# A two-block transformer kernel on one core: three first steps on unsplit weights, the beginning's sums taken off GpSimd, softplus read from PSUM, GpSimd's half of the low part

## The chip, the cores and the metric

One core of one Trainium2 chip runs the whole program. The metric is the device time of an execution in microseconds, as the median of several runs. TensorE is the matmul engine, VectorE, ScalarE and GpSimd the others that compute, SyncE issues all the loads.

## What is computed

Two transformer blocks follow one another on 256 tokens of width 1024, in fp32. Only the start of the first and one detail of the second matter here:

```
mod = silu(c) @ w_ada + b_ada                     # shift, scale, gate
u   = rms_norm(x, ln1) * (1 + scale1) + shift1
xbc = silu(causal_conv4(u @ w_in[xbc]) + bias)    # 4096 columns
dt  = softplus(u @ w_in[dt] + dt_bias)            # 32 heads
...                                               # scan, gates, MLP
log_f = log_sigmoid(h @ w_in_2[fg] + b_f)         # second block, 8 heads
```

A product of two fp32 matrices is made either as one fp32 matmul (two instructions, here called unsplit), or in three passes over rounded halves: high x high, high x low, low x high (split).

## The kernel before, in words

The work is a list of steps, made by `plan()`. A step is one tile of weights, 1024 x 256 as a rule (1 MB), which makes two blocks (nb 0 and 1) of 128 output columns by 256 tokens. Steps 0 to 15 are `xbc`, the convolution stage; then come `cc`, `cx`, `cb`, the gates and the rest. Every engine runs its own program over the same list, and semaphores tie them.

For a split step ScalarE makes the high part of the weights (`split_hi`, line 739), VectorE the low part, raw minus high (`split_lo`, 1434). For the steps in `TAILS` (4 to 17) VectorE makes only the first five of eight k-tiles and GpSimd the other three (`split_tail`, 668). TensorE then runs 48 matmuls (`product_part`, 1169). The raw weights go through a ring of three buffers (`NRAW`), the halves through three more (`NHL`).

The first `NAT` = 2 steps are unsplit (`first_part`, 1132): they read the raw weights and the fp32 input `uf`. Step 0 has a buffer of its own, `first_w`.

The beginning: SyncE loads c as a broadcast to all partitions (512 KB), all parameters (372 KB), x (1 MB), then modulation tiles 0 to 7 (1 MB each) with steps 0, 1 and 2 among them (step 0 behind tile 3, step 1 behind tile 5, step 2 behind tile 7), then step 3. The stream list sets this order. ScalarE applies silu to c, squares x, and takes the root of the sum of squares (767 to 777). TensorE sums the squares (1095) and fills time with `keep_busy` (1117), 16 matmuls ahead of the first product and three after each of five pairs. VectorE multiplies each modulation tile with c (`early_ada`, 1492), two products a tile. GpSimd multiplies x with the root (659); ScalarE scales and shifts it twice, to the rounded high part `uh` (848) and to `uf` (849); GpSimd subtracts them to the low part `ul` (633).

In the convolution stage ScalarE starts each block from PSUM (940), VectorE adds three taps (1641), ScalarE applies silu (992) and frees the buffer. Two buffers (`cv`) take turns, and three banks (acc0 to acc2) with a few spare ones. The dt product (1379) stands behind step 3, its transposes (1385) behind step 5's first block; VectorE adds the bias (1655), and softplus is made by ScalarE (824 to 827) and VectorE (1474 to 1483) behind step 5. The sums over dt (1351 to 1354) stand in step 8. The forget gate `fg` in the second block goes the same way (1632, the same softplus, sums at 1402).

A matmul in a stage waits for its inputs and for its bank; `free` holds for each bank which semaphore says that it was read.

Of the kernel before, what the change touches and what calls it, by code (L numbers as in the profile page):

```python
# [16 lines left out]
F32 = mybir.dt.float32  # L17
# [28 lines left out]
NAT = 2  # L46
# [20 lines left out]
def plan():  # L67
# [62 lines left out]
    for n, s in enumerate(steps):  # L130
        if s.k:
            s.banks = steps[n - 1].banks
            continue
        s.banks = []
        for nb in range(NB):
# [6 lines left out]
        if s.group == 3:  # L142
            spare[n + 1], spare[n + 2] = [None, "M0"], ["M1", "M2"]
# [24 lines left out]
def param_rows(w):  # L168
# [18 lines left out]
    rows[1, at:at + 1] = w["diff_norm_g_2"]  # L187
    rows[2] = w["ssm_conv_w"].reshape(P, P)
# [5 lines left out]
def build(nc, a, out):  # L194
# [11 lines left out]
    SOFT_AT = X0 + 5  # L206
    CUM_AT = SOFT_AT + 3
    TAIL_KT, TAILS = 5, range(X0 + 4, X0 + 18)
# [24 lines left out]
    for k, kind in enumerate(("up", "gt")):  # L233
        for m in range(2):
# [20 lines left out]
    stream = [("ada", 0), ("ada", 1), ("ada", 2), ("ada", 3), ("step", 0), ("ada", 4), ("ada", 5), ("step", 1),  # L255
              ("ada", 6), ("ada", 7), ("step", 2), ("step", 3), ("dt", 0)]
    for n in range(4, NS):
# [6 lines left out]
    with ExitStack() as ctx, ExitStack() as programs:  # L264
# [135 lines left out]
        ssm_w = par[:, 2, :]  # L400

# [22 lines left out]
        def raw_of(n):  # L424
            if n == 0:
                return first_w[:, :, :]
            return raw[:, (n - 1) % NRAW, 0:steps[n].kts, 0:steps[n].cols]

        def raw_name(n):

            return f"raw_in{(n - 1) % NRAW}" if n else "first_in"

        def wait_raw(eng, n):

            eng.wait_ge(S(raw_name(n)), 16 * ((n - 1) // NRAW + 1) if n else 16)
# [56 lines left out]

        def split_late(n):
# [34 lines left out]
        def _(sp):  # L528
            sp.dma_start(cact[:, :], a["c_rows"][0:1, :].to_broadcast([P, D])).then_inc(S("c_in"), 16)
            sp.dma_start(par_all[:, :], a["params"]).then_inc(S("par_in"), 16)  # L530
            sp.dma_start(xT[:, :, :], a["x"].rearrange("p (k t) -> p k t", t=T)).then_inc(S("x_in"), 16)
            for item in stream:
                kind, n = item
                if kind == "c2":
                    sp.wait_ge(S("col_sum"), C2COL)
                    sp.dma_start(cact[:, :], a["c_rows"][1:2, :].to_broadcast([P, D])).then_inc(S("c2_in"), 16)
                    continue
                if kind == "col":
                    if n >= 2:
                        sp.wait_ge(S("col_sum"), n - 1)  # L540
                    sp.dma_start(colw[:, n % 2, :], a["ada_cols"][n]).then_inc(S(f"col_in{n % 2}"), 16)
# [13 lines left out]
                elif n - NRAW >= 1:  # L555
# [11 lines left out]
        def _(pool):  # L567
# [88 lines left out]
            pool.wait_ge(S("xroot"), 1)  # L656
            pool.wait_ge(S("ada_sum"), NB)
# [74 lines left out]
        def _(act):  # L732
# [20 lines left out]
            def x_square(n, b):  # L753

                if n == 0:
                    act.wait_ge(S("x_in"), 16)
# [74 lines left out]
            act.wait_ge(S("par_in"), 16)  # L831
            act.wait_ge(S("c_in"), 16)
            act.activation(cact[:, :], cact[:, :], ACT.Silu).then_inc(S("cact"), 1)
            log_exp_table()
            for i in range(KB):
                x_square(0, i)
            x_root(0)
            act.activation(nega[:, :], hb[:, 1, :], ACT.Exp).then_inc(S("nega"), 1)
            act.wait_ge(S("lam_dots"), 1)
            act.activation(small[:, 4:6], small[:, 2:4], ACT.Exp).then_inc(S("lam_exp"), 1)  # L840
            for b in range(KB):
                if b == KB - 1:
                    split_hi(2)
                act.wait_ge(S("f_ready"), U1 + b + 1)
                act.wait_ge(S("gain0"), b + 1)
                act.wait_ge(S("ada_sum"), NB * (b + 1))
# [49 lines left out]
            for n in range(NS):  # L896
                s = steps[n]
                if 3 <= n < NS - 2 and not split_late(n) and n not in LATE:
# [20 lines left out]
                for nb in range(NB):  # L919
# [15 lines left out]
                    if s.kind == "xbc":  # L935
                        i = NB * s.j + nb
                        fb = (i + 16) % 32
                        if i >= 2:
                            act.wait_ge(S("silu_done"), i - 1)
                        act.activation(cv[:, i % 2, :], ps, ACT.Identity, bias=ssm_b[:, fb:fb + 1],  # L940
# [46 lines left out]
                    if X0 <= n and NB * (n - X0) + nb - 1 in range(32):  # L987
# [4 lines left out]
                        act.activation(dst, cv[:, i % 2, :], ACT.Silu).then_inc(S("silu_done"), 1)  # L992
# [29 lines left out]
                    if split_late(n):  # L1022
                        attn_slot(NB * (n - I0) + nb)
                    if n == I0 and nb == 0:
# [3 lines left out]
                    if n < 2 and nb == 0:  # L1028
                        split_hi(n + 3)
                    if n == 4 and nb == 0:  # L1030
                        act.wait_ge(S("dt_mm"), 1)
                        act.activation(gt[0:HEADS, 0, :], M0[0:HEADS, 0:T], ACT.Copy).then_inc(S("dt_t"), 1)
                    if n == FG + 1 and nb == 0:
                        act.wait_ge(S("acc_ready"), steps[FG].g + NB)
                        act.activation(cv[0:8, 0, :], BANK[steps[FG].banks[0]][0:8, 0:T], ACT.Copy).then_inc(S("fg_t"), 1)
# [4 lines left out]
                    if n == CUM_AT and nb == 0:  # L1040
                        act.wait_ge(S("ac_done"), 1)
                        act.activation(cum_t[0:2 * HEADS, 0:T], M3[0:2 * HEADS, T:2 * T], ACT.Copy).then_inc(S("cum_hi"), 1)
                if n == SOFT_AT:
                    log1p_exp_parts(dtr[:, 1:6, :], dtr[:, 0, :], 0)
                if n == FG + 2:
                    log1p_exp_parts(fgr[:, 1:6, :], fgr[:, 0, :], 1)
# [22 lines left out]
        def _(pe):  # L1069
# [44 lines left out]
            def keep_busy(count):  # L1114

                for _ in range(count):
                    pe.matmul(M1[:, 0:T], ones[:, :], tri[:, :], start=True, stop=True)  # L1117

            x_sum(0)
            pe.wait_ge(S("pc"), N_CONST)  # L1120
            keep_busy(16)

            def first_part(n, nb, i):
# [7 lines left out]
                pe.wait_ge(S("act_hi"), i + 1)  # L1131
# [53 lines left out]
            def products(n, nb):  # L1185
# [16 lines left out]
                if size > 1 and nb == 0:  # L1202
                    if size == 3:
                        for i in range(6):
                            first_part(0, 0, i)
                            first_part(0, 1, i)
                            if i < 5:
                                keep_busy(3)
                        for i in range(6):
                            first_part(1, 0, i)  # L1210
                            first_part(1, 1, i)
                        for i in range(6, KB):
                            for m, b in ((0, 0), (0, 1), (1, 0), (1, 1)):
                                first_part(m, b, i)
                    order = [(m, b, i) for i in range(KB) for m in range(n + NAT * (size == 3), n + size) for b in range(NB)]
# [123 lines left out]
            for n in range(NS):  # L1339
                s = steps[n]  # L1340
                for nb in range(NB):
# [3 lines left out]
                    if n == CUM_AT and nb == 0:  # L1345
                        pe.wait_ge(S("dta_done"), 1)
                        take("M3")
                        for t in range(TT):
                            o = M3[:, t * HEADS:(t + 1) * HEADS]
# [490 lines left out]
```

## Time and profile before

| what | value |
|---|---|
| median of 3 runs | 916.72 us (916.63 to 918.53) |
| profiled execution | 919.89 us |
| its span, first to last instruction | 918.2 us |
| TensorE busy | 890.8 us (97%) |
| VectorE, ScalarE, GpSimd busy | 666.1, 543.2, 317.3 us |
| mean granted clock of TensorE | 0.996 |

The profile is one execution. All times in rows are microseconds from the start of its span. Engines are written PE (TensorE), PEld (its weight loads), DVE (VectorE), ACT (ScalarE), POOL (GpSimd) and SPq (SyncE's queue). An L number is a line of the kernel. A row of a timeline has start, duration, engine, line, operation, output<-inputs, shape and count; in brackets stands the idle time ahead of it and who ended it. An fp32 matmul is two instructions.

### The profile page before, as it was taken

The page shows a single profiled execution, that of the slowest core. Times are in us where ns is not written, and L with a number is a line of the kernel's source. Part 1 is how long each engine was busy: PE and PEld are TensorE (multiplying, and loading weights), DVE is VectorE, ACT ScalarE, POOL GpSimd, SP SyncE. Part 2 cuts the span into 40 slices and gives each one's busy share as a digit, 9 for nine tenths or more (in the row PEclk, how much of TensorE's full clock was granted, in tenths as well). Part 3 has the DMA queues.
Part 4 walks back from the last instruction along what each step waited for, and adds up shares of the span by engine and source line. Part 5 has one row for each costly group of instructions (what it writes and reads, how often), then busy time and mean ns, then how long its engine had stood idle before and what let it go on. Part 6 is the DMA issues. An engine that isn't in the chain of part 4 may idle for free.

```text
span 918.2 us, 17872 instructions
## 1 busy us (share of the span) xinstructions
PE 890.8 (97%) x7390; PEld 859.1 (94%) x7390; DVE 666.1 (73%) x878; ACT 543.2 (59%) x844; POOL 317.3 (35%) x280
## 2 busy tenths in 40 slices
PE   5999999999999999999999999989999989999998
PEld 4899999999999999999999999978888989999998
DVE  5988887887776868768888767677985587755442
ACT  4577556456877864477556444566787765444431
POOL 5723223444377811176654111120003652112100
PEclk9999999999999999999999999998999999999999
DMA  8755556666686679853988887423333449754560
GB/s 364 294 213 183 184 185 229 229 230 241 229 312 229 259 267 307 296 180 138 329 296 283 308 313 284 162 93 129 116 128 131 142 160 328 276 201 173 176 226 24
DMA packets 36113, 203.03 MB, mean 221 GB/s; under 512 B 4928, under 2 KB 6080, under 8 KB 17216
## 3 DMA queue, kind: packets, MB, share of 16 engines
q1 hardware_dynamic: 36032, 201.89, 61.2%
q8 instruction: 58, 0.95, 0.4%
q14 instruction: 23, 0.19, 0.1%
HBM read 200.82 MB, written 1.05 MB: 220 GB/s over the span
## 4 chain that ended last, share of the span: by engine, by line
PE 73%; issue 13%; DVE 5%; POOL 4%; ACT 4%; DMA 1%; SPq 0%; POOLq 0%; ACTq 0%; DVEq 0%
PE acc L1169 62%; ACT w_hi L739 2%; PE m L1117 1%; POOL rt L627 1%; PE acc L1132 1%; POOL ul L633 1%; DVE w_lo L1434 1%; DMA xT<-in_x 1%; PE m L1252 1%; PE m L1095 1%; DVE fr L1458 1%; POOL maps L683 1%; DMA raw<-in_tiles 1%; PE m L1169 1%; POOL ycl L633 0%
## 5 line engine op out<-in xcount | busy, mean ns | idle before, releaser
L1434 DVE TENSOR_TENSOR w_lo<-raw,w_hi 128x2048 fp32r<-128x2048 f32 (+1 forms) x141 | 313.3, 2223 | 130.5 <-ACT w_hi L739 130.3
L1169 PE MATMUL acc<-uh,w_hi 128*128 128x256 f32 x1320 | 374.1, 283 | 4.3 <-POOL ul L633 2.1
L1169 PE MATMUL acc<-ul,w_hi 128*128 128x256 f32 x1320 | 366.9, 278 | 0.0
L1169 PE MATMUL acc<-uh,w_lo 128*128 128x256 f32 x1320 | 366.8, 278 | 0.0
L739 ACT ACTIVATE w_hi<-raw 128x2048 fp32r<-128x2048 f32 x141 | 266.2, 1888 | 76.9 <-PE acc L1169 76.2
L1169 PEld LDWEIGHTS acc<-uh,w_hi 128*128 128x128 f32 x1320 | 249.6, 189 | 11.4 <-issue 4.7
L1169 PEld LDWEIGHTS acc<-ul,w_hi 128*128 128x128 f32 x1320 | 249.2, 189 | 0.4 <-issue 0.2
L1169 PEld LDWEIGHTS acc<-uh,w_lo 128*128 128x128 f32 x1320 | 248.9, 189 | 0.0
L1169 PE MATMUL acc<-hidh,w_hi 128*128 128x256 f32 x432 | 119.2, 276 | 0.0
L1169 PE MATMUL acc<-hidl,w_hi 128*128 128x256 f32 x432 | 119.2, 276 | 0.0
L1169 PE MATMUL acc<-hidh,w_lo 128*128 128x256 f32 x432 | 119.2, 276 | 0.0
L1805 DVE CUSTOM_DVE_ANT_0 colw<-colw,cact,par_all 128x1024 f32<-128x1024 f32 x80 | 117.8, 1480 | 0.0
L633 POOL TENSOR_TENSOR hidl<-fr,hidh 128x256 fp32r<-128x256 f32 x54 | 73.6, 1365 | 116.1 <-ACT hidh L748 116.1
L1169 PEld LDWEIGHTS acc<-hidh,w_hi 128*128 128x128 f32 x432 | 81.1, 188 | 0.0
L1169 PEld LDWEIGHTS acc<-hidh,w_lo 128*128 128x128 f32 x432 | 81.1, 188 | 0.0
L1169 PEld LDWEIGHTS acc<-hidl,w_hi 128*128 128x128 f32 x432 | 81.1, 188 | 0.0
L1641 DVE SCALAR_TENSOR_TENSOR cv<-acc,par_all,cv 128x255 f32<-128x255 f32 (+2 forms) x87 | 41.4, 481 | 10.4 <-ACT cv L940 8.3
L668 POOL TENSOR_TENSOR w_lo<-raw,w_hi 128x768 fp32r<-128x768 f32 x14 | 25.9, 1854 | 65.0 <-DVE w_lo L1434 65.0
L633 POOL TENSOR_TENSOR ycl<-fr,ych 128x256 fp32r<-128x256 f32 x16 | 19.2, 1198 | 80.5 <-ACT ych L748 80.5
L627 POOL TENSOR_TENSOR rt<-rt,sq 128x256 f32<-128x256 f32 x20 | 23.2, 1173 | 55.9 <-ACT sq L767 55.9
L748 ACT ACTIVATE hidh<-fr 128x256 fp32r<-128x256 f32 x54 | 22.2, 411 | 34.1 <-DVE fr L1720 27.0
L1169 PE MATMUL acc<-ych,w_hi 128*128 128x256 f32 x128 | 36.1, 282 | 0.9 <-POOL ycl L633 0.9
(373 smaller groups left out, 1604.8 us busy)
## 6 DMA issues: line engine op xcount, KB each, us to landing
raw<-in_tiles SPq DMA_DIRECT2D x137, 1024.0 KB, 5.7
colw<-in_ada_cols SPq DMA_DIRECT2D x80, 512.0 KB, 5.5
ada_w<-in_ada_tiles SPq DMA_DIRECT2D x8, 1024.0 KB, 16.9
raw<-in_rest SPq DMA_DIRECT2D x4, 768.0 KB, 4.8
cact<-in_c_rows SPq DMA_DIRECT2D x2, 512.0 KB, 4.3
xT<-in_x SPq DMA_DIRECT2D x1, 1024.0 KB, 7.2
first_w<-in_tiles SPq DMA_DIRECT2D x1, 1024.0 KB, 16.8
out<-xT SPq DMA_DIRECT2D x8, 128.0 KB, 3.9
```

Of the source, the lines that this page charges most:

```text
L627: pool.tensor_tensor(rt[:, x, :], first, sq[:, k % 4, :], ALU.add).then_inc(S("sq_added"), 1)
L633: pool.tensor_tensor(lo, uf[:, i, :] if i < YC else fr[:, i % NF, :], hi.bitcast(F32), ALU.subtract).then_inc(S("act_lo"), 1)
L668: pool.tensor_tensor(lo, raw_of(n)[:, TAIL_KT:KB, :], hi.bitcast(F32), ALU.subtract).then_inc(S("lo_tail"), 1)
L683: pool.tensor_tensor(EXS[q % 4], EXS[q % 4], sc[:, q // 4 % 2, :], ALU.mult).then_inc(S("mul_done"), 1)
L739: act.activation(w_hi[:, n % NHL, 0:s.kts, 0:s.cols], raw_of(n), ACT.Copy)\
L748: act.activation(hi, x, ACT.Copy).then_inc(S("act_hi"), 1)
L1095: pe.matmul(M4[:, 0:T], ones[:, :], sq[:, i % 4, :], start=(i == 0), stop=(i == KB - 1))\
L1117: pe.matmul(M1[:, 0:T], ones[:, :], tri[:, :], start=True, stop=True)
L1169: ins = pe.matmul(o, l, r, start=(s.k == 0 and i == 0 and not j), stop=(s.last and i == s.kts - 1 and j == 2))
L1434: dve.tensor_tensor(lo, raw_, hi.bitcast(F32), ALU.subtract).then_inc(S("lo_ready"), 1)
L1641: ins = dve.scalar_tensor_tensor(cv[:, i % 2, o:T], ps[:, 0:T - o], ssm_w[:, 32 * tap + fb:32 * tap + fb + 1], cv[:, i % 2, o:T], ALU.mult ...
L1805: dve.tensor_tensor_reduce(w, w, cact[:, :], 1.0, ada_b[:, c:c + 1], ALU.mult, ALU.add, mod[:, c:c + 1]).then_inc(S("col_sum"), 1)
```

## The change

- SyncE loads c into one partition (4 KB), then 128 of the 744 parameter columns, modulation tile 0, x in two halves, the other parameters, and then tiles 1 to 7 with steps 0, 1, 2 among them; step 3 comes behind tile 7, then step 4 and dt. ScalarE applies silu to the one row, TensorE spreads it over the partitions with two matmuls against ones, ScalarE copies the two halves out of PSUM.
- VectorE multiplies x with gain and root in one operation (`scaled`), so GpSimd's eight multiplications go, and ScalarE only adds the shift, first to `uf`, then to `uh`. VectorE makes the low part of inputs 0 to 3 in one operation, GpSimd the others once all inputs are made.
- `NAT` is 3. Step 1's raw weights lie in `colw`, the later column buffer, and the ring starts with step 2. The order of the unsplit matmuls is written out (`HEAD`), with 15 fillers at three places (`HEAD_BUSY`), and other fillers ahead (6 and 8 small ones, then 6).
- The convolution stage has its banks written out, eight at first; its buffers are four (`cv` and two of `fr`).
- dt's product moves to step 4, its low part from VectorE to GpSimd; softplus starts behind step 8 and VectorE's part behind step 9; the sums move to step 12 and to M0; transposes of x start three half-steps later. The bias is added by ScalarE ahead of the transposes, and softplus reads the transposed PSUM directly. One VectorE addition of the bias, the 1 + e and the maximum with zero leave VectorE's chain.
- `TAIL_KT` is 4: GpSimd makes four of eight k-tiles of the low part in the tail steps.

```diff
-NAT = 2
+NAT = 3
+HEAD = ((0, 0), (0, 1), (0, 2), (1, 0), (1, 1), (1, 2), (0, 3), (1, 3), (2, 0), (2, 1), (0, 4), (1, 4), (2, 2),
+        (2, 3), (2, 4), (0, 5), (1, 5), (2, 5), (0, 6), (1, 6), (2, 6), (0, 7), (1, 7), (2, 7))
+HEAD_BUSY = {1: 10, 2: 2, 7: 3}
+CONV_BANKS = ["acc0", "acc1", "acc2", "M0", "M1", "M2", "M3", "M4", "acc0", "acc1", "acc2", "M1", "M2", "M3", "M4", "acc0"] +\
+    (4 * ["acc1", "acc2", "M1", "M2", "acc0"])[0:16]
...
-    SOFT_AT = X0 + 5
-    CUM_AT = SOFT_AT + 3
-    TAIL_KT, TAILS = 5, range(X0 + 4, X0 + 18)
+    DT_AT = X0 + 4
+    SOFT_AT = DT_AT + 4
+    CUM_AT = X0 + 12
+    XT_SLOT = 21
+    N_EARLY = 5
+    N_DVE_LO = 4
+    TAIL_KT, TAILS = 4, range(X0 + 4, X0 + 18)
...
-    stream = [("ada", 0), ("ada", 1), ("ada", 2), ("ada", 3), ("step", 0), ("ada", 4), ("ada", 5), ("step", 1),
-              ("ada", 6), ("ada", 7), ("step", 2), ("step", 3), ("dt", 0)]
+    stream = [("ada", 0), ("x", 0), ("x", 1), ("par", 0), ("ada", 1), ("step", 0), ("ada", 2), ("ada", 3), ("step", 1),
+              ("ada", 4), ("step", 2), ("ada", 5), ("ada", 6), ("ada", 7), ("step", 3), ("step", 4), ("dt", 0)]
...
+        def conv_buf(i):
+
+            return cv[:, i % 2, :] if i % 4 < 2 else fr[:, i % 2, :]
...
-            sp.dma_start(cact[:, :], a["c_rows"][0:1, :].to_broadcast([P, D])).then_inc(S("c_in"), 16)
+            sp.dma_start(cact[0:1, :], a["c_rows"][0:1, :]).then_inc(S("c_in"), 16)
...
-            for b in range(KB):
-                pool.tensor_tensor(uf[:, b, :], xT[:, b, :], rt[:, 0, :], ALU.mult).then_inc(S("f_ready"), 1)
-                if b:
-                    lo_part(U1 + b - 1)
-            lo_part(U1 + KB - 1)
+            pool.wait_ge(S("f_ready"), KB)
+            pool.wait_ge(S("act_lo"), N_DVE_LO)
+            for b in range(N_DVE_LO, KB):
+                lo_part(U1 + b)
+            pool.wait_ge(S("dt_hi"), 1)
+            pool.tensor_tensor(dt_lo[:, :, :], dt_raw[:, :, :], dt_hi[:, :, :].bitcast(F32), ALU.subtract).then_inc(S("dt_lo"), 1)
...
-            def log1p_exp_parts(w, z, k):
-
-                act.wait_ge(S(("dt_z", "fg_z")[k]), 1)
+            def log1p_exp_parts(w, z, relu, k, sign):
+
+                act.wait_ge(S(("dt_tr", "fg_tr")[k]), 1)
                 link(act.activation(w[:, 0, :], z, ACT.Abs))
-                act.activation(w[:, 1, :], w[:, 0, :], ACT.Exp, scale=-1.0).then_inc(S("sp_e"), 1)
+                act.activation(relu, z, ACT.Relu, scale=sign).then_inc(S(("dt_z", "fg_z")[k]), 1)
+                if k == 0:
+                    log_exp_table()
+                link(act.activation(w[:, 1, :], w[:, 0, :], ACT.Exp, scale=-1.0))
+                act.activation(w[:, 2, :], w[:, 1, :], ACT.Identity, bias=ones[:, 0:1]).then_inc(S("sp_w"), 1)
                 act.wait_ge(S("sp_w"), k + 1)
                 act.activation(w[:, 3, :], w[:, 2, :], ACT.Ln).then_inc(S("sp_ln"), 1)
...
-                act.activation(hi, uf[:, b, :], ACT.Identity, bias=SH[0][:, b:b + 1], scale=gain[:, 0, b:b + 1])
-                act.activation(uf[:, b, :], uf[:, b, :], ACT.Identity, bias=SH[0][:, b:b + 1], scale=gain[:, 0, b:b + 1])\
-                   .then_inc(S("act_hi"), 1)
+                act.activation(uf[:, b, :], fr[:, b % NF, :], ACT.Identity, bias=SH[0][:, b:b + 1]).then_inc(S("uf_ready"), 1)
+                act.activation(hi, fr[:, b % NF, :], ACT.Identity, bias=SH[0][:, b:b + 1]).then_inc(S("act_hi"), 1)
...
+            pe.wait_ge(S("pc"), 2)
+            warm(6)
+            pe.wait_ge(S("c_silu"), 1)
+            for half, bank in enumerate((M2, M3)):
+                pe.matmul(bank[:, :], ones[0:1, :], cact[0:1, half * D // 2:(half + 1) * D // 2], start=True, stop=True)\
+                  .then_inc(S("c_spread"), 1)
+            free["M2"] = free["M3"] = ("cact", 1)
+            warm(8)
             x_sum(0)
             pe.wait_ge(S("pc"), N_CONST)
-            keep_busy(16)
+            take("M3")
+            keep_busy(6, M3[:, 0:T])
...
-                        for i in range(6):
-                            first_part(0, 0, i)
-                            first_part(0, 1, i)
-                            if i < 5:
-                                keep_busy(3)
-                        for i in range(6):
-                            first_part(1, 0, i)
-                            first_part(1, 1, i)
-                        for i in range(6, KB):
-                            for m, b in ((0, 0), (0, 1), (1, 0), (1, 1)):
+                        for at, (m, i) in enumerate(HEAD):
+                            for b in range(NB):
                                 first_part(m, b, i)
+                            keep_busy(HEAD_BUSY.get(at, 0), M3[:, 0:T])
...
+                if n == 0:
+                    dve.wait_ge(S("xroot"), 1)
+                if n >= NF:
+                    dve.wait_ge(S("act_hi"), n - NF + 1)
+                dve.wait_ge(S("gain0"), n + 1)
+                dve.scalar_tensor_tensor(fr[:, n % NF, :], xT[:, n, :], gain[:, 0, n:n + 1], rt[:, 0, :], ALU.mult, ALU.mult)\
+                   .then_inc(S("f_ready"), 1)
```

## Rows read from the trace of the kernel before

**Rows 1.** Waits of TensorE in the whole run: us in total, times, longest.
```profile
PE m L1095 <- ACT sq L767: 9.5, 1, 9.5
...
PE acc L1169 <- DVE cv L1641: 1.5, 1, 1.5
...
PE m L1402 <- DVE dta L1776: 0.7, 1, 0.7
...
PE m L1379 <- DVE dt_lo L1649: 0.4, 1, 0.4
```

**Rows 2.** Timeline of TensorE in the first 49 us.
```profile
9.52 6.65 PE L1095 MATMUL m<-sq,ones 128*128 128x256 f32 x16 [9.52 <-ACT sq L767]
16.00 7.07 PE L1117 MATMUL m<-tri,ones 128*128 128x256 f32 x32
22.91 1.03 PE L1132 MATMUL acc<-uf,first_w 128*128 128x256 f32 x4
...
43.01 0.47 PE L1169 MATMUL m<-uh,w_hi 128*128 128x256 f32 x1
...
48.65 0.28 PE L1169 MATMUL acc<-uh,w_hi 128*128 128x256 f32 x1
```

**Rows 3.** Busy time by stretch: one us of the sums; clock, DMA, GB/s last.
```profile
9.50:10.50 1.00, 0.98 (x2) 0.82 (x3) 0.00 (x0) 0.79 (x3) 0.00 (x0) 1.00 1.01 426
```

**Rows 4.** VectorE: tile view of the modulation products (ns min/median/max), and its timeline.
```profile
L1492 DVE CUSTOM_DVE_ANT_0 ada_w<-ada_w,cact,par_all x16: 1275/1736/1841, 11.6 to 37.4; 128x1024 f32<-128x1024 f32 x16
...
6.47 0.23 DVE L1499 TENSOR_TENSOR par_all<-par_all 128x64 f32<-128x64 f32 x1 [6.47 <-DMA par_all<-in_params]
...
7.81 0.37 DVE L1508 COPY dsk<-par_all 64x16 f32<-64x16 f32 x2
...
39.72 2.29 DVE L1434 TENSOR_TENSOR w_lo<-raw,w_hi 128x2048 fp32r<-128x2048 f32 x1 [0.48 <-ACT w_hi L739]
...
142.33 0.48 DVE L1676 SCALAR_TENSOR_TENSOR cv<-stg,par_all,cv 128x256 f32<-128x256 f32 x1
```

**Rows 5.** Timeline of GpSimd: two low parts of inputs, one tail of weights.
```profile
20.05 0.73 POOL L633 TENSOR_TENSOR ul<-uf,uh 128x256 fp32r<-128x256 f32 x1
...
22.40 1.71 POOL L633 TENSOR_TENSOR ul<-uf,uh 128x256 fp32r<-128x256 f32 x1
...
52.47 1.85 POOL L668 TENSOR_TENSOR w_lo<-raw,w_hi 128x768 fp32r<-128x768 f32 x1 [9.87 <-DVE w_lo L1434]
```

**Rows 6.** Timeline of ScalarE: silu, root, shift, split, table load.
```profile
6.47 1.06 ACT L833 ACTIVATE cact<-cact 128x1024 f32<-128x1024 f32 x1 [4.16 <-DMA par_all<-in_params]
...
16.71 0.42 ACT L777 ACTIVATE rt<-rt 128x256 f32<-128x256 f32 x1
...
18.95 0.59 ACT L849 ACTIVATE uf<-uf,mod,gain 128x256 f32<-128x256 f32 x1
...
37.77 1.91 ACT L739 ACTIVATE w_hi<-raw 128x2048 fp32r<-128x2048 f32 x1 [0.36 <-DMA raw<-in_tiles]
...
72.08 1.28 ACT L825 ACT_TABLE_LOAD   x1
```

**Rows 7.** Loads: KB each and us to landing, for single issues at 2.19 and 9.43.
```profile
raw<-in_rest SPq DMA_DIRECT2D x1, 32.0 KB, 3.4
...
ada_w<-in_ada_tiles SPq DMA_DIRECT2D x1, 1024.0 KB, 9.2
...
raw<-in_tiles SPq DMA_DIRECT2D x1, 1024.0 KB, 28.3
```

**Rows 8.** Timeline: the wide form on TensorE and on ScalarE.
```profile
637.47 1.02 PE L1369 MATMUL m<-sq,blk 128*128 128x512 f32 x2
...
631.18 0.69 ACT L776 ACTIVATE rt<-m,eps 128x512 f32<-128x512 f32 x1
```

More of the change, by code:

```diff
@@ L134, in plan @@
         s.banks = []
+        if s.kind == "xbc":
+            s.banks = CONV_BANKS[NB * n:NB * n + NB]
+            turn = 2
+            continue
         for nb in range(NB):
@@ L187, in param_rows @@
     rows[1, at:at + 1] = w["diff_norm_g_2"]
+    rows[1, at + 1, 0:HEADS] = w["dt_bias"].reshape(-1)
+    rows[1, at + 2, 0:8] = w["b_f_2"].reshape(-1)
     rows[2] = w["ssm_conv_w"].reshape(P, P)
@@ L830, in _ @@
             act.activation(small[:, 9:10], eps[:, 0:1], ACT.Silu)
-            act.wait_ge(S("par_in"), 16)
             act.wait_ge(S("c_in"), 16)
-            act.activation(cact[:, :], cact[:, :], ACT.Silu).then_inc(S("cact"), 1)
+            act.activation(cact[0:1, :], cact[0:1, :], ACT.Silu).then_inc(S("c_silu"), 1)
             log_exp_table()
+            for half, bank in enumerate((M2, M3)):
+                act.wait_ge(S("c_spread"), half + 1)
+                ins = act.activation(cact[:, half * D // 2:(half + 1) * D // 2], bank[:, :], ACT.Copy)
+            ins.then_inc(S("cact"), 1)
             for i in range(KB):
@@ L897, in _ @@
                 s = steps[n]
-                if 3 <= n < NS - 2 and not split_late(n) and n not in LATE:
+                if N_EARLY + 2 <= n < NS - 2 and not split_late(n) and n not in LATE:
                     split_hi(n + 2)
@@ L1023, in _ @@
                         attn_slot(NB * (n - I0) + nb)
+                    if n == FG + 2 and nb == 0:
+                        log1p_exp_parts(fgr[:, 1:6, :], BANK[steps[FG].banks[0]][:, T:T + TT * 8], fgr[:, 0, :], 1, -1.0)
                     if n == I0 and nb == 0:
@@ L1112, in x_sum, with warm, keep_busy @@
                     free["M3"] = ("xroot", ROOT[n])
-            def keep_busy(count):
+            def warm(count):
                 for _ in range(count):
-                    pe.matmul(M1[:, 0:T], ones[:, :], tri[:, :], start=True, stop=True)
+                    pe.matmul(M1[:, 0:P], ones[:, :], ones[:, :], start=True, stop=True)
+            def keep_busy(count, to=M1[:, 0:T]):
+                for _ in range(count):
+                    pe.matmul(to, ones[:, :], tri[:, :], start=True, stop=True)
+            pe.wait_ge(S("pc"), 2)
+            warm(6)
+            pe.wait_ge(S("c_silu"), 1)
+            for half, bank in enumerate((M2, M3)):
+                pe.matmul(bank[:, :], ones[0:1, :], cact[0:1, half * D // 2:(half + 1) * D // 2], start=True, stop=True)\
+                  .then_inc(S("c_spread"), 1)
+            free["M2"] = free["M3"] = ("cact", 1)
+            warm(8)
             x_sum(0)
             pe.wait_ge(S("pc"), N_CONST)
-            keep_busy(16)
+            take("M3")
+            keep_busy(6, M3[:, 0:T])
             def first_part(n, nb, i):
@@ L1373, in _ @@
                         attn_slot(NB * (n - I0) + nb)
-                    if n == 3 and nb == 1:
+                    if n == DT_AT and nb == 1:
                         pe.wait_ge(S("dt_lo"), 1)
@@ L1493, in early_ada, with scaled @@
                                              mod[:, c:c + 1]).then_inc(S("ada_sum"), 1)
+            def scaled(n):
                 dve.wait_ge(S("ada_sum"), NB * n + 1)
@@ L1629, in _ @@
                         dve.tensor_tensor(stg[:, nb, 0:NX], bank[:, 0:NX], mx[:, :], ALU.mult).then_inc(S("late_ready"), 1)
-                    if n == FG + 2 and nb == 0:
-                        dve.wait_ge(S("fg_tr"), 1)
-                        dve.tensor_tensor(fgr[:, 0, :].rearrange("p (t h) -> p t h", h=8),
-                                          BANK[steps[FG].banks[0]][:, T:T + 16].rearrange("p (t h) -> p t h", h=8),
-                                          bf.unsqueeze(1).to_broadcast([P, TT, 8]), ALU.add).then_inc(S("fg_z"), 1)
                     if s.kind == "xbc":
```

159 lines of the change are left out of this document (83 added, 76 removed).

## The prediction

> **What bounds the kernel now.** I read the waits of TensorE over the whole run first, because its stream is what the time is made of; the reader is to see in them how little is left outside the beginning. One wait of 9.5 us stands ahead of the first matmul; the others that the change touches are 1.5 us for a convolution (VectorE still holds the PSUM bank), 0.7 us for the forget gate's sums and 0.4 us for the low part of the dt weights [rows 1]. Then I read TensorE's timeline. Useful work starts with the eight sums of squares at 9.52, filler runs from 16.00, the first product on unsplit weights starts at 22.91, the first split step (step 2) at 43.01 and step 3 at 48.65 [rows 2]. A split step therefore costs 48.65 - 43.01 = 5.64 us. A full-width fp32 matmul costs 6.91 / 16 = 0.43 us (32 instructions from 16.00 to 22.91, two to a matmul), so an unsplit step of 16 costs 6.9 us. Steps 0 and 1 need 13.8 us, yet from 22.91 to 43.01 lie 20.1 us: the rest is filler, because inputs come late.
>
> Why they come late is in VectorE's rows. Its sixteen products for the modulation run from 11.6 to 38.6, with a median of 1.74 us against a minimum of 1.28 [rows 4], and GpSimd's operations in the same stretch take 0.73 or 1.71 us [rows 5]: the two slow each other down. So the beginning is bounded by VectorE and GpSimd in turn, and TensorE is kept warm with filler.
>
> **The change, part by part.** All times below are from the span's start.
>
> *Loads.* The same queue is filled in another order, with the 512 KB broadcast of c replaced by 4 KB, and x and most parameters behind the first modulation tile. Rates come from two landings: the first modulation tile, issued at 2.19, landed 9.2 us later, at 11.4, with 2932 KB up to its end; step 2's, issued at 9.43, landed at 37.7 with 13172 KB [rows 7]. That is 26.3 us for 10 x 1024 KB, or 2.63 us each. After the change: modulation tile 0 (1092 KB) at 6.7, tile 1 (3448 KB) at 12.7, tile 7 (12664 KB) at 36.4, step 3 (13688 KB) at 39.0. Step 4 follows 2.6 us later and is no term.
>
> *c by TensorE.* No row has a 4 KB load; the 32 KB one took 3.4 us [rows 7], which is the upper bound; I take it: c lands at 4.2. Silu 1.06 us [rows 6], to 5.3. Two spreading matmuls of 128x512, 1.02 us each at full pace [rows 8], 2.04 at half, and a copy out of 0.69 [rows 8] after the last: 8.0 at full pace, 10.1 at half. I take 9.5, nearer to half, since the first matmuls of the present kernel also ran at half pace: 6.65 us for 16 instructions, against 7.07 for 32 right behind them [rows 2].
>
> *Sums apart from GpSimd.* VectorE: tile 0 from 9.5, two products of 1.27, to 12.0; eight small operations, 1.7 us (6.47 to 8.18 now [rows 4]), to 13.7; tile 1 has landed, to 16.3; gain and scaled product 0.6 (a 128x256 form takes 0.48 [rows 4]), to 16.9; ScalarE adds the shift in 0.59 [rows 6]: the first input is ready at 17.5. VectorE's later tiles wait for loads, not for GpSimd: tile 7 lands at 36.4, input 7 is scaled at 36.4 + 2.5 + 0.6 = 39.5. GpSimd's multiplications are gone, and so is what they cost VectorE.
>
> *Three unsplit steps.* 48 matmuls of 0.43 are 20.7 us, and 15 fillers stand among them (6.5 us), unconditional. TensorE thus needs 27.2 us from 17.5: it ends at 44.7. Nothing in between is later than its turn: step 1's weights land at 23.2 for 25.3, step 2's at 28.5 for 30.9, input 6 is ready at 37.5 for 39.5. The other bound is the last input: ScalarE splits step 3's high part ahead of it, lands 39.0 + 1.91 [rows 6] = 41.0, + 0.59 = 41.6, and six matmuls (2.6) follow: 44.2. So TensorE itself binds, by half a microsecond. Step 3 starts at 44.7 instead of 48.65: **4.0 us**. Its weights' low part (VectorE, 2.29 [rows 4], from 41.0) is there at 43.3; GpSimd's four last low inputs start at 39.5 and take between 4 x 0.73 and 4 x 1.71 [rows 5], so the last is there between 42.4 and 46.4, and is wanted at 44.7 + 7 x 0.35 = 47.1: hidden by 0.7 us.
>
> *dt.* Its low part goes to GpSimd and its product from step 3 to step 4, behind 5.6 us more of TensorE's work: the 0.4 us wait [rows 1] goes, **0.4 us**. The same 24 matmuls stay.
>
> *Eight banks and four convolution buffers; softplus from the bank.* The 1.5 us wait [rows 1] stands where ScalarE, between two convolutions, does the dt softplus: two table loads of 1.28 [rows 6] and a VectorE add in between. Now the chain needs no VectorE operation in between, is started one stage later than its input, and TensorE has results of at least two more steps to put down first. It goes: **1.5 us**. What is late next is step 4's tail on GpSimd: VectorE's low part of step 3 ends at 43.3, one convolution (three taps of 0.48 [rows 4]) at 44.8, its silu (a 128x256 form, 0.42 [rows 6]) at 45.2, ScalarE's high part of step 4 at 47.1, VectorE's half (2.29 / 2) at 48.3, GpSimd's half (2.47, below) at 50.8; TensorE wants it at 44.7 + 5.64 + 1.4 = 51.7. Covered by 0.9; without the cover the excess is paid once.
>
> *Forget gate.* VectorE loses three small operations of its chain and the wait for ScalarE inside it; the 0.7 us [rows 1] goes: **0.7 us**.
>
> *GpSimd's half.* 768 columns took 1.85 us [rows 5], so 1024 take 1.85 x 4/3 = 2.47; VectorE saves a k-tile, 2.29 / 8 = 0.29, a step. Fourteen steps, and TensorE's list of waits has none on GpSimd's weights: nothing. What hides it is the work on two earlier steps that TensorE has before it wants the tail; without it, up to 14 x 0.6 = 8 us.
>
> *Queues.* SP: step 5's load waits for step 2's end (44.7), lands some 5.5 us later, wanted at 58; the first two columns wait for step 1, long done; the dt load sits behind step 4's. GpSimd's queue: dt's low part stands ahead of the first tail and waits for ScalarE's copy behind its second convolution start; the tail is not held, since VectorE's half comes later still. x transposes three slots later: same instructions, nothing.
>
> **Sum:** 4.0 + 0.4 + 1.5 + 0.7 = 6.6 us. Against the profiled execution's 919.9 us that is 913.3. The median shown is 916.72, 3.2 lower, so the forecast is 916.7 - 6.6 = **910.1 us**.
>
> **A rule to weigh.** The granted clock reads 1.00 while the first sums run at half pace [rows 3], so the pace is the better witness. Half pace is the lower of the two levels, 1.2 against 2.4 GHz, and the engine had done nothing before. The Trainium skill, page "TensorE: Matmul & The Clock Gate", section "Part 1: The HAM clock gate", says that the default is the throttled state and that activity releases it; by that rule the new early bursts with pauses between them may leave the sums of squares slow. That is the first rival.
>
> **Rivals.**
> 1. *Sums of squares still at half pace.* Spreads end at 9.4, eight small fillers at 12.8, sums 6.65 more, to 19.5; root 0.96 (16.17 to 17.13 now [rows 2, 6]), scaling and shift 1.2: first input at 21.6, 4.1 us later, and fixed fillers pass it all on. 914.2 us. For it: today's first 6.65 us. Against: TensorE now has work from the beginning on. Chance 0.14.
> 2. *Loads later.* Step 3's landing is 0.5 us from binding; should the queue lose 2 to 3 us in its many entries, uf 7 is that late: 912.6. Chance 0.10.
> 3. *GpSimd's tail becomes the bound* in the convolution stage, 14 x 0.6 = 7.9 us lost: 918.0 if in full, 914 in half. Against: its cover above. Chance 0.07.
> 4. *Slower:* the lower clock lasts into the unsplit steps, as rival 1 but past the first input, because the unbroken filler right ahead of them shrinks from 16 matmuls to 6. Each matmul then costs 0.43 more. It decides from 20 matmuls on (8.6 us against 6.6 + 1.8); with half of the 48 and 12 fillers it is 15.5: 925.6 us. Against: from 17.5 on TensorE has no pause in my working. Chance 0.05.
>
> **How the numbers follow.** No change in measurable terms is 0.2%, 1.8 us. The forecast has 0.60, rivals 0.14, 0.10, 0.07 and 0.05, the rest (0.04) is a stall that I don't see. Faster: 0.60 + 0.14 + 0.10 + half of rival 3 = 0.87; same 0.06; slower 0.07. The lower end is the full-pace spread (first input at 16.0, 908.6) less 0.8 for smaller waits: 907.8. The upper end takes in rivals 1 and 2: 914.6.
>
> **What would show it.** First unsplit product at 17 to 18 (rival 1: 21 to 22); hardly an idle gap until step 3 at 44 to 45; VectorE's products near 1.28 each; no wait for a convolution near 76 us; no wait of the forget gate's matmuls; no wait of TensorE on GpSimd's low part. A step 3 start beyond 47, or new waits of over 2 us between 45 and 140, would make the prediction wrong.

## The result and the profile after

| what | before | after |
|---|---|---|
| median, runs side by side | 918.24 us (10 runs) | 914.14 us (10 runs, 912.88 to 916.0) |
| ratio, 95% interval | | 0.9956 [0.9948, 0.9965] |
| profiled execution, its span | 919.89, 918.2 us | 913.4, 911.5 us |
| TensorE, VectorE, ScalarE, GpSimd busy | 890.8, 666.1, 543.2, 317.3 us | 893.2, 658.8, 540.0, 311.0 us |

Faster by 4.1 us, where 6.6 was forecast. The forecast time, 910.1, is 4.0 too low: 1.5 of it is the base (the ten runs of before have a median 1.5 above that of the three shown earlier), 2.5 is gain that did not come. The two profiled executions differ by 6.5 us. That looks like the forecast, but it is the luck of one pair, as the windows of the first two experiments show.

The waits of TensorE in the changed kernel, whole run (us in total, times, longest):

```profile
PE m L1331 <- DVE qk L1792: 2.5, 1, 2.5
PE m L1152 <- POOL stg L605: 2.1, 1, 2.1
...
PE m L1308 <- ACT xs L1027: 0.8, 1, 0.8
...
PE m L1343 <- ACT exb L854: 0.2, 1, 0.2
```

The four waits of [rows 1] are gone: 9.5 us for the squares, 1.5 for a convolution, 0.7 for the forget gate, 0.4 for dt's low part. New are 2.1 us ahead of the first matmul, 0.8 us for x ahead of its transposes, and 0.2 us behind the forget gate. The wait for `qk` is not new: the unchanged kernel has it too. The wait at L1343 is not the forget gate's own: the transposes of the attention weights there use the bank that ScalarE's part of softplus has to read first.

TensorE's timeline in the beginning of the changed kernel, which answers to [rows 2]:

```profile
2.14 2.93 PE L1152 MATMUL m<-ones 128*128 128x128 f32 x12 [2.14 <-POOL stg L605]
4.99 3.78 PE L1163 MATMUL m<-cact,ones 1*128 1x512 f32 x4
8.70 3.39 PE L1152 MATMUL m<-ones 128*128 128x128 f32 x16
11.93 3.62 PE L1130 MATMUL m<-sq,ones 128*128 128x256 f32 x16
15.39 2.75 PE L1157 MATMUL m<-tri,ones 128*128 128x256 f32 x12
17.98 1.89 PE L1181 MATMUL acc<-uf,first_w 128*128 128x256 f32 x8
...
44.98 0.47 PE L1218 MATMUL m<-uh,w_hi 128*128 128x256 f32 x1
```

The first unsplit product is at 17.98 instead of 22.91, step 3 at 44.98 instead of 48.65, 3.7 us earlier. From 17.98 to 44.98 are 27.0 us without a pause, the prediction's 27.2. Ahead of it the reader sees where the time goes: six small fillers (12 instructions), the two spreads of c, eight small fillers (16 instructions), and only then the sums of squares. The spreads take 3.78 us for four instructions; in another execution of the same kernel they take 2.10 (below).

VectorE in the changed kernel, its timeline, against [rows 4]:

```profile
9.59 1.28 DVE L1531 CUSTOM_DVE_ANT_0 ada_w<-ada_w,cact,par_all 128x1024 f32<-128x1024 f32 x1 [9.59 <-ACT cact L869]
...
16.54 0.48 DVE L1544 SCALAR_TENSOR_TENSOR fr<-xT,gain,rt 128x256 f32<-128x256 f32 x1 [0.23 <-ACT rt L806]
...
83.04 2.23 DVE L1578 TENSOR_SCALAR nega<-nega 128x32 f32<-128x32 f32 x1
...
91.39 1.19 DVE L1516 TENSOR_SCALAR cct<-cct 128x64 f32<-128x64 f32 x1
...
94.75 1.51 DVE L1697 SCALAR_TENSOR_TENSOR cv<-acc,par_all,cv 128x255 f32<-128x255 f32 x3
```

A modulation product takes 1.28 us here, no longer 1.74, and the first starts at 9.59, near the forecast 9.5. The first scaled input then waits 0.23 us, for the root: the sums of squares end last, not VectorE. The lower rows are the new wait. VectorE's softplus chain begins at 91.39 and ends ahead of 94.75, and behind it stands the convolution that ScalarE and then TensorE wait for, in ScalarE's timeline:

```profile
96.30 0.42 ACT L1027 ACTIVATE xs<-cv 128x256 f32<-128x256 f32 x1 [3.22 <-DVE cv L1697]
...
98.87 0.40 ACT L1027 ACTIVATE xs<-cv 128x256 f32<-128x256 f32 x1
```

TensorE's transpose starts at 99.30, right behind 98.87 + 0.40. Two of VectorE's small operations there are far too long: 2.23 us for 128x32, and 1.19 for 128x64, where the matching operations of the kernel before took 0.18 and 0.20. GpSimd's timeline shows what ran beside them:

```profile
82.82 2.40 POOL L697 TENSOR_TENSOR w_lo<-raw,w_hi 128x1024 fp32r<-128x1024 f32 x1 [1.83 <-DVE w_lo L1476]
90.13 2.41 POOL L697 TENSOR_TENSOR w_lo<-raw,w_hi 128x1024 fp32r<-128x1024 f32 x1 [4.90 <-DVE w_lo L1476]
```

Both began inside one of GpSimd's tails and ended within 0.05 us of its end: 83.04 + 2.23 = 85.27 against 85.22, and 91.39 + 1.19 = 92.58 against 92.54. The Trainium skill, page "SBUF — State Buffer", section "🔬 SBUF: two separate sides", calls the port pair that VectorE and GpSimd share an exclusive lock for certain kinds of operations: who starts first holds it for a whole instruction, and the other waits. The trace agrees. The second hold-up is 1.0 us, on the chain that ends in the 0.8 us wait. No run takes it away whole; the one that shortens it is below.

### The profile page after: what moved, and what is told of

It reads as the page before. It is cut to its first block, busy times and chain, and to the rows that moved or that the text cites. A ratio compares the mean times of both kernels' runs of the same rounds, so it can differ in the third digit from the quotient of the medians.

```text
span 911.5 us, 17859 instructions
## 1 busy us (share of the span) xinstructions
PE 893.2 (98%) x7386; PEld 859.8 (94%) x7386; DVE 658.8 (72%) x879; ACT 540.0 (59%) x848; POOL 311.0 (34%) x269
## 4 chain that ended last, share of the span: by engine, by line
PE 74%; issue 13%; POOL 5%; ACT 4%; DVE 4%; POOLq 0%; ACTq 0%; DVEq 0%
PE acc L1218 60%; PE m L1218 3%; ACT w_hi L768 2%; POOL rt L656 1%; PE acc L1181 1%; PE m L1181 1%; POOL ul L662 1%; PE m L1157 1%; PE m L1294 1%; PE m L1152 1%; DVE fr L1500 1%; POOL maps L712 1%; PE m L1411 1%; POOL ycl L662 0%; PE m L1356 0%
## 5 line engine op out<-in xcount | busy, mean ns | idle before, releaser
L1476 DVE TENSOR_TENSOR w_lo<-raw,w_hi 128x2048 fp32r<-128x2048 f32 (+1 forms) x140 | 307.7, 2198 | 134.6 <-ACT w_hi L768 134.4
L1218 PE MATMUL acc<-uh,w_hi 128*128 128x256 f32 x1224 | 346.0, 283 | 2.7 <-POOL ul L662 2.1
L1218 PE MATMUL acc<-ul,w_hi 128*128 128x256 f32 x1224 | 339.9, 278 | 0.0
L1218 PE MATMUL acc<-uh,w_lo 128*128 128x256 f32 x1224 | 339.8, 278 | 0.0
L1218 PEld LDWEIGHTS acc<-uh,w_hi 128*128 128x128 f32 x1224 | 230.8, 189 | 9.1 <-issue 4.2
L1218 PEld LDWEIGHTS acc<-ul,w_hi 128*128 128x128 f32 x1224 | 230.8, 189 | 0.4 <-issue 0.2
L1218 PEld LDWEIGHTS acc<-uh,w_lo 128*128 128x128 f32 x1224 | 230.4, 188 | 0.0
L697 POOL TENSOR_TENSOR w_lo<-raw,w_hi 128x1024 fp32r<-128x1024 f32 x14 | 33.7, 2407 | 44.5 <-DVE w_lo L1476 44.5
L1218 PE MATMUL acc<-ycl,w_hi 128*128 128x256 f32 x128 | 35.5, 277 | 0.0
## 6 DMA issues: line engine op xcount, KB each, us to landing
first_w<-in_tiles SPq DMA_DIRECT2D x1, 1024.0 KB, 11.6
colw<-in_tiles SPq DMA_DIRECT2D x1, 1024.0 KB, 17.5
```

The lines of the kernel that those rows point to most:

```text
L697: pool.tensor_tensor(lo, raw_of(n)[:, TAIL_KT:KB, :], hi.bitcast(F32), ALU.subtract).then_inc(S("lo_tail"), 1)
L1218: ins = pe.matmul(o, l, r, start=(s.k == 0 and i == 0 and not j), stop=(s.last and i == s.kts - 1 and j == 2))
L1476: dve.tensor_tensor(lo, raw_, hi.bitcast(F32), ALU.subtract).then_inc(S("lo_ready"), 1)
```

## The experiments

All are timed beside the kernel before. The theory to test: the first input's time sets step 3 through a fixed 27 us, and that time moves with the pace of the early matmuls. The rivals: loads bind, the gain is given back in the convolution stage, or it is lost in the second block.

**Both kernels unchanged.** Three runs, no edit: the kernel before, and the changed one twice, on two chips.

> The kernel before, unchanged, to see what varies in it from run to run. Theory A (the beginning of the kernel before does not depend on when TensorE's clock rises, because VectorE and GpSimd bind it): step 3 starts at 48.6 +-0.2 us again and the scan at 139.8 +-0.3; only the stretch at half clock between the two blocks differs (none, 3.4 or 6.8 us), and with it the time, by 1 to 3 us: the first profiled execution had 6.8 us of it, so this one is likely 1 to 3 us shorter. Theory B (the beginning varies too): step 3's start moves by over 1 us.

> The changed kernel, unchanged. Theory A: after the change TensorE binds the beginning, so the time at which its clock rises moves everything behind: the eight sums take between 3.6 us (full pace) and 6.7 (half), and step 3 starts between 45 and 48. Theory B (the start is as steady as before, and the difference between the pair of profiles, 6.7 us, and that of the medians, 4.1, is only the half-clock stretch between the blocks): step 3 at 45.0 +-0.2 again.

> The changed kernel once more. Theory A: the first unsplit product stands 2.4 us behind the end of the sums, wherever that falls between 15.5 and 18.6, and step 3's first product 27.0 us behind the first unsplit one, as in the two looks before. Otherwise: the distance 27.0 changes with the start, since the last input binds.

Before 918.08 us, 0.9996 [0.9986, 1.0007]. After 913.76, 0.9954 [0.9936, 0.9971], and 913.89, 0.9951 [0.9938, 0.9963]. The gain holds at 4.1 to 4.6 us. In the kernel before, the sums of squares took 6.65 and 6.26 us in the two profiled executions, and step 3 still started at 48.65 and 48.63: its start does not follow their pace. In the changed kernel it does. TensorE's timeline of the first of these two executions of the changed kernel,

```profile
8.70 3.78 PE L1152 MATMUL m<-ones 128*128 128x128 f32 x16
12.28 4.83 PE L1130 MATMUL m<-sq,ones 128*128 128x256 f32 x16
...
19.53 1.89 PE L1181 MATMUL acc<-uf,first_w 128*128 128x256 f32 x8
...
46.54 0.47 PE L1218 MATMUL m<-uh,w_hi 128*128 128x256 f32 x1
```

and of the second,

```profile
4.99 2.10 PE L1163 MATMUL m<-cact,ones 1*128 1x512 f32 x4
7.02 2.05 PE L1152 MATMUL m<-ones 128*128 128x128 f32 x16
9.35 3.72 PE L1130 MATMUL m<-sq,ones 128*128 128x256 f32 x16 [0.28 <-ACT sq L796]
...
17.45 1.97 PE L1181 MATMUL acc<-uf,first_w 128*128 128x256 f32 x8 [1.80 <-ACT uf L879]
```

The same 16 small instructions take 3.78 or 2.05 us, the pace of 1.2 or of 2.4 GHz. In one execution the clock has risen at 5 us, in the other only within the sums of squares (4.83 us, between 3.7 and twice that). The granted clock reads 1.00 in both executions here, so its level is read from the pace; in the last group of runs below the row does fall, and the pace at 0.50 is the same half pace. Where the clock rises early, VectorE binds: TensorE waits 1.80 us and starts at 17.45, and step 3 starts at 44.71. Where it rises late, step 3 starts at 46.54. That 17.45 meets the forecast's 17.5 is in part luck, as VectorE's timeline in the second execution shows:

```profile
7.91 1.32 DVE L1531 CUSTOM_DVE_ANT_0 ada_w<-ada_w,cact,par_all 128x1024 f32<-128x1024 f32 x1 [7.91 <-ACT cact L869]
...
13.59 1.28 DVE L1531 CUSTOM_DVE_ANT_0 ada_w<-ada_w,cact,par_all 128x1024 f32<-128x1024 f32 x1 [0.89 <-DMA ada_w<-in_ada_tiles]
```

VectorE starts 1.6 us sooner than forecast and then stands 0.89 us for the second modulation tile, which the forecast had landed at 12.7. So the lower end of the range, a first input at 16.0 with spreads at full pace, did not come either.

The second thing that differs between executions lies between the two blocks, where TensorE stands 2.4 us for `qk`. One stretch of the windows (busy share by engine, then clock, DMA, GB/s) in the kernel before, unchanged,

```profile
622.00:623.00 1.00, 1.00 (x7) 1.00 (x6) 0.50 (x5) 1.00 (x5) 0.00 (x0) 0.50 0.62 90
```

in the profiled execution of the changed kernel,

```profile
618.00:619.00 1.00, 1.00 (x6) 1.00 (x6) 0.67 (x6) 0.85 (x4) 0.00 (x0) 0.50 0.55 82
```

and in the first of its two repeats,

```profile
618.00:619.00 1.00, 1.00 (x9) 1.00 (x10) 1.00 (x1) 0.00 (x0) 0.00 (x0) 1.00 0.00 0
```

The granted clock fell to 0.50 behind that pause, or it didn't. Summed over the windows of 1 us (one minus the clock, each), the profiled execution of before lost 0.17 + 6 x 0.5 + 0.25 = 3.4 us there, that of the changed kernel 0.15 + 3 x 0.5 + 0.06 = 1.7, the repeat nothing. So 1.7 of the 6.5 us by which the first pair differs has no cause in the change that any run shows.

**No fillers among the unsplit matmuls.** All 15 leave.

```diff
-HEAD_BUSY = {1: 10, 2: 2, 7: 3}
+HEAD_BUSY = {}
```

> The changed kernel without the 15 fillers among the unsplit matmuls. If TensorE's own work binds the beginning (27.2 us from the first input), step 3's start is then set by the last input: 41.6 + 2.6 = 44.2, 0.8 us sooner than the 45.0 seen, and runs with a late first input are repaired, so the median falls by 0.8 to 2 us. If the last input binds already: no change. If the fillers are needed for the clock, matmuls at half pace appear among the unsplit ones and step 3 starts 2 to 8 us later.

912.18 us, 0.9934 [0.992, 0.9948], 1.6 less than the changed kernel timed beside it, though the intervals overlap. TensorE's timeline:

```profile
19.46 1.89 PE L1181 MATMUL acc<-uf,first_w 128*128 128x256 f32 x8
22.70 1.13 PE L1181 MATMUL acc<-uf,first_w 128*128 128x256 f32 x4 [1.35 <-ACT uf L879]
...
28.54 1.99 PE L1181 MATMUL m<-uf,raw 128*128 128x256 f32 x8 [0.39 <-DMA raw<-in_tiles]
...
38.63 1.13 PE L1181 MATMUL acc<-uf,first_w 128*128 128x256 f32 x4 [1.02 <-ACT uf L879]
...
42.22 1.13 PE L1181 MATMUL acc<-uf,first_w 128*128 128x256 f32 x4 [0.73 <-ACT uf L879]
```

The start is a late one (19.46, as in the first repeat), and still step 3 starts at 44.72, against 46.54 with the fillers. From the first product to step 3 are now 25.3 us instead of 27.0: of 6.5 us of filler, 1.7 are won; the rest turns into the four waits shown (3.5 us) and into the matmuls' slower starts and ends around them. Now the last input binds, at 42.2. The prediction's other bound, 41.6 for that input and 44.2 for step 3, is thus right to 0.6 us. No clock was lost: the granted clock stays at 1.00, and the pauses, 0.4 to 1.4 us, left the matmuls' pace as it was. This settles the theory on the start: the fillers are unconditional work, and without them a late start is no longer handed on.

**Fewer fillers ahead of the sums.** First the eight small ones behind the spreads leave, then the six ahead of them too.

```diff
@@ first run
-            warm(8)
@@ second run
-            warm(6)
...
-            warm(8)
```

> The changed kernel without the eight small fillers ahead of the sums of squares. Theory A (the first input is late because the sums are late: they stand behind 3.3 us of half-pace filler): the sums start at 9.4 to 9.6 instead of 12.3, the first unsplit product at 17.4 to 18.6 instead of 18.0 to 19.5, step 3 as much sooner, and the median falls by 0.7 to 1.5 us. Rival (the filler is what raises the clock): the sums run wholly at half pace, end at 16.2 or later, and the unsplit matmuls begin at half pace too: step 3 later than 46.5.

> The changed kernel without either group of small fillers, so that TensorE spreads c as soon as its silu is done (3.5 us instead of 5.0) and sums right behind. Theory A (the first input waits for the sums, the sums for TensorE): c is spread 1.5 us sooner, VectorE starts at 8.0 instead of 9.6, the sums start near 8.5, the first unsplit product stands at 16.6 to 17.4 against 18.0 to 19.5, step 3 at 44.2 to 44.6, and the spread over runs narrows. If the fillers bring the full pace: sums at half pace to the end and the unsplit products, too, at half pace for some us: step 3 behind 46.

913.5 us, 0.9954 [0.9941, 0.9967], and 913.07, 0.9947 [0.9934, 0.9961]: neither can be told from the changed kernel. The sums start earlier, at 9.75 and 9.46, but run at nearly half pace, 5.85 and 5.58 us instead of 3.6 to 4.8; the first product stands at 18.03 and 17.57, step 3 at 45.04 and 44.71. In these executions, what the fillers cost ahead of the sums, they give back in pace.

**GpSimd's half undone.** VectorE makes five k-tiles again.

```diff
-    TAIL_KT, TAILS = 4, range(X0 + 4, X0 + 18)
+    TAIL_KT, TAILS = 5, range(X0 + 4, X0 + 18)
```

> The changed kernel with GpSimd's share of the low part back at three of eight k-tiles. Prediction: no term, so within 0.3 us. Rival: GpSimd's longer tail (2.4 us against 1.85) holds up VectorE's small operations of the softplus (one took 2.23 us instead of 0.18, one 1.19 instead of 0.20), and so makes the new 0.8 us wait of the x transposes for ScalarE near 99 us: then that wait shrinks to under 0.3 and the time falls by 0.5.

915.7 us, 0.9967 [0.9956, 0.9978]. TensorE's timeline has one wait that grows, from 0.81 us to

```profile
101.58 0.41 PE L1308 MATMUL m<-ident,xs 128*128 128x128 f32 x2 [1.68 <-ACT xs L1027]
```

From step 3 to the second scan's scores are 104.5 us here, against 103.3 to 103.8 in six executions with this stage as in the changed kernel (its own three, and those that only lack fillers). The half is worth some 0.9 us, and it works through VectorE, which comes sooner to the convolution that the transposes wait for. The rival in the expectation did not come. GpSimd's shorter tail did shorten VectorE's hold-up, in VectorE's and GpSimd's timelines:

```profile
93.96 0.64 DVE L1516 TENSOR_SCALAR cct<-cct 128x64 f32<-128x64 f32 x1
...
92.69 1.86 POOL L697 TENSOR_TENSOR w_lo<-raw,w_hi 128x768 fp32r<-128x768 f32 x1 [5.03 <-DVE w_lo L1476]
```

The operation again ends with GpSimd's (94.60 against 94.55) and takes 0.64 us instead of 1.19, and yet the wait grew: VectorE's fifth k-tile, 1.48 us a step instead of 1.22, costs more there than the hold-up. The rest of the 1.9 us between the medians is not settled by this run: its intervals overlap.

**Transposes two half-steps later still.**

```diff
-    XT_SLOT = 21
+    XT_SLOT = 23
```

> The changed kernel with the x transposes two half-steps later. The wait of 0.8 us near 99 us was new and in no term of the prediction. If it is a transpose that stands in TensorE's program ahead of a silu which the softplus on VectorE and ScalarE holds up, it goes whole and the distance from step 3 to the scan's second scores shrinks by 0.8; the time falls by 0.8. If TensorE would have waited for that stage anyway (bank or low part), a wait of the same size appears at a product nearby and nothing is gained.

911.81 us, 0.994 [0.9927, 0.9954]. The 0.8 us wait is gone, and GpSimd's tail is late next, in TensorE's timeline:

```profile
100.74 0.38 PE L1218 MATMUL m<-uh,w_hi 128*128 128x256 f32 x1 [0.41 <-POOL w_lo L697]
```

Step 3 to the scores takes 102.97 us; in the two runs below with the same edit it takes 103.28 and 103.19, against 103.3 to 103.8 without it: some 0.4 less. That much is shown; the interval of the whole time does not part this run from the changed kernel.

**Three banks in the convolution stage**, from the ninth block on, as before the change.

```diff
-CONV_BANKS = ["acc0", "acc1", "acc2", "M0", "M1", "M2", "M3", "M4", "acc0", "acc1", "acc2", "M1", "M2", "M3", "M4", "acc0"] +\
-    (4 * ["acc1", "acc2", "M1", "M2", "acc0"])[0:16]
+CONV_BANKS = ["acc0", "acc1", "acc2", "M0", "M1", "M2", "M3", "M4"] + 8 * ["acc0", "acc1", "acc2"]
```

> The changed kernel with the convolution stage back on three banks from step 4 on (the first four steps keep eight). The prediction put the 1.5 us wait down to banks and the softplus together. If the banks carry it: a wait of 1 to 2 us for a convolution comes back near 85 to 95 us, behind ScalarE's softplus, and the time is 1 to 2 us longer. If the softplus without VectorE's steps in its chain carries it: no such wait, within 0.3 us.

924.17 us, 1.008 [1.0059, 1.0101]: slower than either kernel. The waits of TensorE between 40 and 140 us,

```profile
PE acc L1217 <- DVE cv L1696: 4.1, 2, 3.5
PE acc L1217 <- DVE fr L1696: 4.1, 2, 2.1
```

and its windows of 5 us behind two of these pauses:

```profile
70.00:75.00 5.00, 2.96 (x20) 2.77 (x19) 4.65 (x9) 2.97 (x8) 2.37 (x1) 0.86 0.13 33
75.00:80.00 5.00, 5.00 (x38) 5.00 (x36) 2.08 (x5) 2.47 (x3) 0.00 (x0) 0.80 0.53 198
...
135.00:140.00 5.00, 5.00 (x32) 5.00 (x31) 2.64 (x2) 0.69 (x2) 0.00 (x0) 0.66 0.77 271
```

The waits are 8.2 us, and the clock that falls behind them costs 5 x (0.14 + 0.20 + 0.34) = 3.4 more, together 11.6; the scores start at 159.81 instead of the 148.35 of the early starter above, 11.5 later, though step 3 starts equally early (44.61). Neither expectation came: no wait stands near 85 to 95, and the sum is far above 2 us. The longest wait, 3.5 us up to 65.11, left the granted clock at 1.00; it fell behind those of 2.0 and 2.1 us. The banks carry far more than the one wait that the prediction priced; what part of its 1.5 us the softplus has, this run does not show.

**The better parts together.** The eight fillers leave, those among the unsplit matmuls too, and the transposes come later; then also without the six.

```diff
@@ both runs
-HEAD_BUSY = {1: 10, 2: 2, 7: 3}
+HEAD_BUSY = {}
...
-    XT_SLOT = 21
+    XT_SLOT = 23
...
-            warm(8)
@@ second run, besides
-            warm(6)
```

> The changed kernel without the small fillers, without the fillers among the unsplit products, and with the transposes two half-steps later. If the three are worth what each is by itself and the last input then binds (41.6 + 2.6): step 3 at 44.2 to 44.7, no wait near 99, and a time 2.2 to 3 us under the changed kernel's, near 911.5. If the clock needs the filler: half pace among the unsplit products, and slower than the kernel without inner fillers alone.

> The same, and without the fillers among the unsplit products, and with the x transposes two half-steps later: the four edits together. The last input (step 3's weights split ahead of it, 41.6 to 42.1, plus 2.6) then binds, so step 3 at 44.2 to 44.7 as without the fillers alone: within 0.5 us of the version that keeps the first six small fillers (911.05). Rival: an earlier start of VectorE also brings the last input forward, then 1 us less.

911.05 us, 0.9931 [0.9918, 0.9943], all five runs within 0.9 us; and 911.74, 0.9933 [0.992, 0.9945]. The first is the best version here, 7.0 us below the kernel before, and its interval ends at 0.9943, where that of the changed kernel's ten runs begins at 0.9948; against the intervals of both repeats it overlaps. TensorE's timeline, then two stretches of its windows (clock, DMA, GB/s last):

```profile
4.99 2.05 PE L1163 MATMUL m<-cact,ones 1*128 1x512 f32 x4
9.42 6.66 PE L1130 MATMUL m<-sq,ones 128*128 128x256 f32 x16 [2.38 <-ACT sq L796]
...
9.00:10.00 1.00, 0.58 (x1) 0.50 (x2) 1.00 (x3) 1.00 (x4) 0.21 (x1) 0.50 1.11 447
14.00:15.00 1.00, 1.00 (x4) 0.82 (x3) 1.00 (x3) 0.00 (x0) 0.00 (x0) 0.50 1.01 426
```

The spreads ran at full pace, then TensorE stood 2.38 us where the eight fillers had been, the granted clock fell to 0.50, and the sums took 6.66 us, the half pace of the kernel before (6.65). The first product stands at 18.50, and still step 3 starts at 44.60. With the late starts of 19.46 and 18.43 in the two other runs without the inner fillers it starts at 44.72 and 44.73: the start no longer depends on when the clock rises.

## Why the prediction was right, and where it was not

- **What bounds the beginning.** Right in the main. The parts that moved off GpSimd's path brought what the rows promised: modulation products of 1.28 us, 27.0 us from the first product to step 3 (27.2), ScalarE's split of step 3 at 39.72 (landing forecast at 39.0). Two agreements are partly luck. The first modulation product starts at 9.59 (forecast 9.5), but c had landed by 2.32 and not at 4.2: the spreads stood behind the six fillers until 4.99 and ran wholly at half pace. The low inputs ended at 46.6, by the wanted 47.1, with no wait, though input 7 was scaled only at 41.6 (forecast 39.5): from 32.3 on VectorE's own work set its pace, not the loads, and GpSimd's four then took 4.93 us.
- **The step that failed: the first input at 17.5.** It was taken from VectorE's path alone. The sums of squares are a second path to the same input, and were carried as rival 1 only, all or nothing: full pace, or 6.65 us and a first input at 21.6. The runs lie between. In six executions with this beginning (the three of the changed kernel, and those with the undone half, the later transposes and the three banks) the first product stands at 17.98, 19.53, 17.45, 19.38, 18.79 and 17.31, each time 2.4 us behind the end of the sums, but for the two where VectorE binds (17.45 and 17.31); step 3 starts at 44.98, 46.54, 44.71, 46.39, 45.79 and 44.61, a mean of 45.5. The term of 4.0 us measured 3.1. The row with the granted clock [rows 3] was rightly not trusted; the conclusion that the early work would warm the engine in time held in two executions of six. The rule of the Trainium skill that the prediction weighed (page "TensorE: Matmul & The Clock Gate", section "Part 1: The HAM clock gate"), that activity releases the clock, agrees in its direction. The moment, with the same work ahead of it, lay anywhere from 5 us to the sums.
- **dt and the convolution wait.** Both waits are gone, 0.4 and 1.5 us, as forecast. For the second, the working rested on the softplus chain and on the work that TensorE has left, and gave the banks too little weight: with three banks the stage loses 11.5 us. The likely reason is that TensorE now enters the stage three unsplit steps ahead and the convolutions fall behind; no run tests that by itself.
- **x transposes: "nothing".** A miss of 0.8 us. The prediction counted the instructions that move and asked what softplus waits for; it didn't ask what stands behind the moved softplus on VectorE. That is a convolution of x, and the transposes wait for it.
- **GpSimd's half: "nothing".** A miss of 0.9 us the other way, at the same place. Its own price was right (2.40 us, forecast 2.47), and rival 3 did not come: in the changed kernel TensorE has no wait on GpSimd's weights.
- **Forget gate.** The wait of 0.7 is gone, but 0.2 to 0.5 us of a new one, for ScalarE's part of softplus, stand at the transposes of the attention weights, which use the same bank: a term of some 0.3.

With the measured sizes the sum is 3.1 + 0.4 + 1.5 - 0.8 + 0.3 = 4.5 us, against 4.1 in the medians (the 0.9 of GpSimd's half is in it already, as it keeps the new wait at 0.8). What stays open: whether the changed kernel gives back some 0.3 us between the first sum over z and the second block's sums over q, where nothing was edited (the stretch takes 340.6 and 341.0 us in two executions of before, 340.9 to 341.6 in three of the changed kernel, hardly beyond the spread), why three banks cost so much, and what decides whether the clock falls between the blocks.

## What to carry to other kernels

Where two paths meet at one input, put both into the sum; a path carried only as a rival with an extreme value hides the middle. Filler that is issued unconditionally turns a late start into time nearly one for one (a start 2.1 us later gave a step 3 that was 1.8 us later), while filler that stands where a wait would stand costs nothing, so try it without first. When a chain is moved to a quieter place, read what is queued behind it on every engine that it uses, and compare several executions before one pair of profiles is read as the gain.

## What was not expected of the hardware

- The clock of the first 15 us differs between executions of the same program: the same 16 small matmul instructions took 2.05 or 3.78 us, and the granted clock reads 1.00 in both.
- A pause of 2.4 us was followed by a half clock in some executions (1.7 to 3.4 us lost) and not in others, and the pauses of 2 us with three banks lost 3.4 us more than themselves, while one of 3.5 us in the same run lost none; pauses of 0.4 to 1.4 us among the unsplit matmuls lost none.
- An operation of VectorE on 128x32 values took 2.23 us instead of 0.18 when it began just behind the start of a GpSimd operation of 2.40 us on SBUF, and 1.67 us when that took 1.84.
